# A three-stage decoder layer on eight cores: mask building, two vector steps and the last output units moved

## The diff under test

1. The seven level masks become one global set, `g["level_mask"]`, and GpSimd builds them in stage one, behind product N_KEYS + NT = 36. Stage three keeps its small statistics tiles `mv` and `small` in their space.
2. The high and low part of the recurrence's output move from n = H_MEAN + 40 to H_MEAN + 52 = 228, behind the split at n = 225.
3. The product of convolution and gate (L1049 before) moves out of `take` into `gate_conv` at r = 9 of the next unit. The masking of the two halo columns (L1043) moves out of `take` to the head of `convolve`, at r = 9.
4. The last two output units run by token half: unit 20 half 0, unit 21 half 0, unit 20 half 1, unit 21 half 1. `output_rows` is called after each half in all four output units, and the second split of unit 21 comes 6 steps earlier.
5. Units 14 and 16 get a third pair of raw buffers, the memory of head 6's keys (`k_raw`), free when head 7's scores begin. Units from 14 on are loaded three units ahead, and every load waits for the last unit in its own buffer.

```diff
@@ prefix, GpSimd @@
+            def level_masks():
+                for n, H in enumerate(LEVELS):
+                    nc.gpsimd.memset(g["level_mask"][n][:], 1.0).then_inc(masks_done, 1)
+                pool.wait_ge(masks_done, NL)
+                for n, H in enumerate(LEVELS):
+                    m = g["level_mask"][n][:].rearrange("p (b x) -> p b x", x=H)
+                    nc.gpsimd.affine_select(out=m, in_=m, compare_op=ALU.is_ge, fill=0.0, base=0,
+                                            pattern=[[-2 * H, C // (2 * H)], [0, H]], channel_multiplier=1).then_inc(masks_done, 1)
...
+                if n == N_KEYS + NT:
+                    level_masks()
@@ mixers @@
-                if n == H_MEAN + 40:
+                if n == H_MEAN + 52:
                     act.wait_ge(yb_done, 1)
                     high_y(0, yb, slice(0, HG))
...
             def convolve(n):
+                dve.wait_ge(unit_taken, position(U_U + n) + 1)
+                nc.vector.tensor_scalar(prod[:, :, 0:HALO], prod[:, :, 0:HALO], mask[:, NT:NT + 1], None, ALU.mult
+                                        ).then_inc(prod_step, 1)
...
+            def gate_conv(n):
+                dve.wait_ge(unit_taken, position(U_ZC + n) + 1)
+                dve.wait_ge(conv_step, CONV_STEPS * n + 2 * TAPS)
+                nc.vector.tensor_tensor(conv[:], conv[:], pre[:, :, 0:OWN], ALU.mult).then_inc(conv_step, 1)
...
+                if r == 9 and i and B_UNITS[(i - 1) % len(B_UNITS)] in (U_ZC, U_ZC + 1):
+                    gate_conv(B_UNITS[i - 1] - U_ZC)
...
-            for n, H in enumerate(LEVELS):
-                nc.gpsimd.memset(level_mask[n][:], 1.0).then_inc(masks_done, 1)
...
-                if n == H_MEAN + 40:
+                if n == H_MEAN + 52:
                     low_y(0, yb, slice(0, HG))
@@ attention_and_output @@
+LAST_TWO = (len(BANKS) - 2, len(BANKS) - 1)
+C_STEP[-4 * KD:] = [(n, half * KD + k) for half in range(2) for n in LAST_TWO for k in range(KD)]
+IN_KEYS = (C_UNITS.index(U_BRANCH) - 2, C_UNITS.index(U_BRANCH))
...
+        def home(i):
+            return 2 if i in PREFETCHED else 1 if i in IN_KEYS else 0
...
+                elif i == IN_KEYS[0]:
+                    sp.wait_ge(z_done, PER_HEAD * (HEADS - 1))
                 else:
-                    after(sp, w_lo_done[piece], i - 2 if i > PREFETCHED[0] else i - 1)
+                    after(sp, w_lo_done[piece], max(u for u in range(i) if home(u) == home(i)))
...
-                            if s == UNIT_START[i - 3 if i > PREFETCHED[0] else i - 2] + 3 + 4 * piece:
+                            if s == UNIT_START[i - 3 if i >= IN_KEYS[0] else i - 2] + 3 + 4 * piece:
                                 load_piece(i, piece)
...
-                        if s == UNIT_START[i] + 10 and i + 1 >= LATE:
+                        if s == UNIT_START[i] + (4 if i + 1 == len(C_UNITS) - 1 else 10) and i + 1 >= LATE:
                             split_second(i + 1)
                     bank, r = C_STEP[s]
-                    if r == 2 * BANKS[bank][3] - 1:
+                    if BANKS[bank][1] == "out" and r % KD == KD - 1:
+                        output_rows(bank, r // KD)
+                    elif r == 2 * BANKS[bank][3] - 1:
                         take(bank)
```

More of the change, by code:

```diff
@@ L779, in mixers @@
         conv = sb("conv", [P, 2, OWN])
-        level_mask = [sb(f"mask{n}", [P, C // 2]) for n in range(NL)]
+        level_mask = g["level_mask"]
         ones, eps, tables = sb("ones", [P, P]), sb("eps", [P, 1]), sb("tables", [P, 1])
@@ L1250 @@
 C_STEP = [(n, r) for n, bank in enumerate(BANKS) for r in range(2 * bank[3])]
+LAST_TWO = (len(BANKS) - 2, len(BANKS) - 1)
+C_STEP[-4 * KD:] = [(n, half * KD + k) for half in range(2) for n in LAST_TWO for k in range(KD)]
+OUT_ROWS = [(c, u) for c in range(D // UW - 2) for u in range(QBLK)] + [(c, u) for u in range(QBLK) for c in (D // UW - 2, D // UW - 1)]
 NSTEPS = len(C_STEP)
@@ L1318, in attention_and_output @@
         spare_loaded = [s_(f"spare_loaded{i}") for i in range(2)]
+        keys_raw_loaded = [s_(f"keys_raw_loaded{i}") for i in range(2)]
         set_up, later_made, fold_made = s_("set_up"), s_("later_made"), s_("fold_made")
@@ L1345, in attention_and_output @@
         spare_raw = dict(w, raw=[spare[:, p * PIECE:(p + 1) * PIECE] for p in range(2)])
+        keys_raw = dict(w, raw=[g["k_raw"][:, p * PIECE:(p + 1) * PIECE] for p in range(2)])
+        def home(i):
+            return 2 if i in PREFETCHED else 1 if i in IN_KEYS else 0
         def raw_of(i):
-            return spare_raw if i in PREFETCHED else w
+            return (w, keys_raw, spare_raw)[home(i)]
         def loaded(i, piece):
-            same = [u for u in range(2, i + 1) if (u in PREFETCHED) == (i in PREFETCHED)]
-            return (spare_loaded if i in PREFETCHED else w_loaded)[piece], 16 * len(same)
+            same = [u for u in range(2, i + 1) if home(u) == home(i)]
+            return (w_loaded, keys_raw_loaded, spare_loaded)[home(i)][piece], 16 * len(same)
         def bank_of(n, half):
@@ L1676, in take @@
                             low_merged(dve, pair)
-                elif kind == "out":
-                    for u in range(QBLK):
-                        output_rows(n, u)
             def output_rows(n, u):
@@ L1829, in build @@
              "ho_hi": sb("ho_hi", [P, KD, HALO + OWN], F32R), "ho_lo": sb("ho_lo", [P, KD, HALO + OWN], F32R)}
+        g["level_mask"] = [sb(f"level_mask{n}", [P, C // 2]) for n in range(NL)]
         g["out_stored"] = ctx.enter_context(nc.semaphore("out_stored"))
@@ L1832, in build @@
         g.update(q_hl=sb("q_hl", [P, HEADS, OWN], F32R), q_lh=sb("q_lh", [P, HEADS, OWN], F32R),
-                 y_bc=sb("y_bc", [P, 4, WB, OWN], F32R), za=sb("za", [P, WB, OWN]),
-                 k_hl=sb("k_hl0", [P, T], F32R), v_hl=sb("v_hl0", [P, NT, P], F32R))
+                 y_bc=sb("y_bc", [P, 4, WB, OWN], F32R), za=sb("za", [P, WB, OWN]))
+        with nc.sbuf_tensor("k_raw", [P, T], F32) as k_raw:
+            pass
+        g.update(k_raw=k_raw, k_hl=sb("k_hl0", [P, T], F32R), v_hl=sb("v_hl0", [P, NT, P], F32R))
         stage(mixers, g, w, par, w_all, scr)
```

31 lines of the change are left out of this document (11 added, 20 removed).

## The computation

```python
h = standardize(x) * (1 + scale) + shift
q_a, k_a, v_a, z_a, q_b, f_b, i_b, z_b, pre_c, post_c, u_c, z_c, g_a, g_b, g_c = split(h @ w_in)
o_a = stick_breaking(q_a, k_a, v_a)            # 8 heads x 64, strictly causal
y_a = o_a * silu(z_a)
o_b = hgrn2(silu(q_b), f_b, i_b)               # 4 heads, recurrence with a 128 x 128 state
y_b = rmsnorm(o_b) * w * silu(z_b)
y_c = post_c * short_conv(pre_c * u_c, w3) * silu(z_c)   # causal, three taps
merged = sum(sigmoid(g_m) * (y_m @ w_branch[m]) for m in (a, b, c))
out = standardize(alpha * x + (1 + gate) * (merged @ w_out)) * ln_g + ln_b
```

## Where the time went without the edit

| what | us |
|---|---|
| median of 3 runs | 833.6 (831.42 to 834.36) |
| profiled execution, its own time | 829.93 |
| its span, slowest core (core 3) | 828.2 |
| spans of the eight cores | 818.9 to 828.2 |
| TensorE busy | 752.8 (91%) |
| VectorE, ScalarE, GpSimd busy | 447.4, 318.4, 284.7 |

### One profiled run, no edit

How to read it: one execution, slowest core, us unless ns; L and a number is a source line. 1 busy time by engine, 2 the same in 40 slices (tenths; PEclk the granted TensorE clock), 3 DMA queues, 4 the chain that set the end, 5 groups by cost and what they waited for, 6 DMA issues and landing times. The chain is left out here.

```text
span 828.2 us, 13561 instructions; the slowest of 8 cores (818.9 to 828.2 us)
## 1 busy us (share of the span) xinstructions
PE 752.8 (91%) x5472; PEld 708.8 (86%) x5472; DVE 447.4 (54%) x623; ACT 318.4 (38%) x513; POOL 284.7 (34%) x272
## 2 busy tenths in 40 slices
PE   1677798999999999999999899897899999999984
PEld 1456688999999889998899899897899999999984
DVE  5686555332433340024300369939487987888586
ACT  3215225321212121121211332243387777777441
POOL 0342022210102130011300676734467677697111
PEclk9979899999999999999999999998999999999998
DMA  8772653684423010020100627493468594672671
GB/s 274 213 232 69 228 172 83 166 259 161 178 90 102 0 32 34 1 64 1 58 8 1 219 96 222 134 234 116 111 154 207 145 239 138 181 202 77 191 242 51
DMA packets 52846, 111.53 MB, mean 135 GB/s; under 512 B 4912, under 2 KB 26416, under 8 KB 51760
## 3 DMA queue, kind: packets, MB, share of 16 engines
q1 hardware_dynamic: 38960, 90.74, 37.8%
q10 hardware_dynamic: 13824, 19.93, 7.7%
HBM read 89.68 MB, written 18.87 MB: 131 GB/s over the span
## 5 line engine op out<-in xcount | busy, mean ns | idle before, releaser
L76 POOL TENSOR_TENSOR w_lo<-w_raw,w_hi 128x1024 fp32r<-128x1024 f32 x30 | 75.2, 2507 | 192.0 <-ACT w_hi L70 191.9
L84 PE MATMUL a_acc<-w_hi,a_hp_hi 128*128 128x256 f32 x448 | 128.8, 287 | 0.0
L84 PE MATMUL a_acc<-w_lo,a_hp_hi 128*128 128x256 f32 x448 | 126.7, 283 | 0.0
L84 PE MATMUL a_acc<-w_hi,a_hp_lo 128*128 128x256 f32 x448 | 126.7, 283 | 0.0
L84 PE MATMUL a_acc<-a_hp_hi,w_hi 128*128 128x512 f32 (+1 forms) x256 | 100.4, 392 | 4.5 <-POOL a_hp_lo L706 4.5
L84 PE MATMUL a_acc<-a_hp_lo,w_hi 128*128 128x512 f32 (+1 forms) x256 | 96.4, 377 | 0.0
L84 PE MATMUL a_acc<-a_hp_hi,w_lo 128*128 128x512 f32 (+1 forms) x256 | 96.0, 375 | 0.0
L1769 POOL TENSOR_TENSOR c_hit<-c_hit,c_left 128x512 f32<-128x512 f32 (+1 forms) x64 | 75.3, 1179 | 45.2 <-DVE c_left L1639 43.7
L70 ACT ACTIVATE w_hi<-w_raw 128x1024 fp32r<-128x1024 f32 x70 | 72.2, 1054 | 37.8 <-DMA w_raw<-in_w_all 18.7
L84 PE MATMUL b_acc<-ho_hi,w_hi 128*128 128x256 f32 (+1 forms) x256 | 76.2, 298 | 11.6 <-DVE w_lo L76 7.7
L84 PEld LDWEIGHTS a_acc<-w_hi,a_hp_hi 128*128 128x128 f32 x448 | 84.8, 189 | 0.0
(11 more groups left out here) (242 smaller groups left out, 1864.6 us busy)
## 6 DMA issues: line engine op xcount, KB each, us to landing
w_raw<-in_w_all SPq DMA_DIRECT2D x70, 512.0 KB, 5.5
a_arena<-in_x SPq DMA_DIRECT2D x16, 512.0 KB, 8.2
values<-a_ev ACTq DMA_DIRECT2D x32, 256.0 KB, 2.2
b_raw<-in_w_all SPq DMA_DIRECT2D x16, 512.0 KB, 4.7
keys<-a_ev ACTq DMA_DIRECT2D x24, 256.0 KB, 3.6
a_ev<-in_w_mod SPq DMA_DIRECT2D x11, 512.0 KB, 7.8
a_arena<-in_w_mod SPq DMA_DIRECT2D x8, 512.0 KB, 4.8
k_hl<-keys SPq DMA_DIRECT2D x8, 512.0 KB, 7.5
```

Source lines behind the costliest of these rows:

```text
L76: return engine.tensor_tensor(w["lo"][unit % 2][:, cols], w["raw"][place][:], w["hi"][unit % 2][:, cols].bitcast(F32), ALU.subtract)
L84: mm = nc.tensor.matmul(out, a, b, start=start and n == 0, stop=stop and n == 2)
```

## Expected

TensorE is full in stage one, so only its later gaps and tail can be won; VectorE with GpSimd paces stage two. Terms 5.3 - 1.6 + 0.8 + 1.0 = 5.5 us take 833.6 to 828.1 us, range 822.5 to 832.0.

## On the chip

The edit saved 0.68% of the run time.

The changed kernel takes **828.93 us** in the median (825.96 to 876.69, 15 runs), against 834.36 (831.26 to 894.21, 15 runs) for the kernel before on the same chip: ratio **0.9932, 95% interval 0.9903 to 0.9962**. (Medians here are over all runs, ratios over the undisturbed ones, so a median can stand higher than its ratio says.) The forecast was 828.1 with a range of 822.5 to 832.0. The profiled execution took 828.07 us.

What follows compares the result with a forecast made beforehand.

Steps and rivals of the forecast that it cites:

- The masks: Stage two, unit 3: moving masks to stage one ends its 1.35 us wait; with the gate product's move, unit 8 starts 3.8 us earlier.
- Level 0's join: Stage two, VectorE: the join, which ended at 485.71, would end near 478.2, 7.5 us earlier.
- the gaps ahead of levels: Stage two, TensorE: three small waits ahead of levels, 0.20, 0.41 and 0.41 us, would go, 1.0 us together.
- rival D: Stage one, 211 to 218 us: masks meet full work and the clock falls, price 9.6 us, 837.7 us; chance 0.05.
- Unit 8's wait: Start of unit 8, stage two: TensorE waits 1.6 us instead of 2.74, as GpSimd's half of the split holds VectorE's.
- The clock behind unit 8: Behind unit 8, stage two: after a wait of 1.6 us the clock doesn't fall, 1.5 us more won.
- Rival C: Stage two: masks did not hold the recurrence; unit 8 waits over 2.4 us, clock falls; 2.1 us won, 831.5; chance 0.15.
- Unit 14's wait: Start of unit 14, stage two: GpSimd's half of unit 15 comes first and holds VectorE's; wait 5.7 us, 1.6 us lost.
- rival A: Unit 14, stage two: VectorE comes first, wait 3.3 us, worth 2.4 us, 825.7 us in all; chance 0.22.
- The slow clock behind unit 14: Behind unit 14, stage two: the low clock's cost stays at 2.8 us, bounds 1.5 and 2.8.
- Unit 13: Unit 13, stage two: the moved halo mask (L1043) changes which instruction is held, worth 0.05 us.
- Third raw buffer and token halves: Stage three: unit 16's wait goes, 0.78 us (bounds 0 and 1.5); tail after the last matmul gains 1.0 us (0 and 2.0).

## Afterwards

### Why the prediction was right, and where it wasn't

**The masks, right.** No masks in stage two, unit 3's wait gone, two of three level gaps gone (one of 0.21 us is left on core 3). Counted from the start of stage two, unit 8 starts 3.6 us earlier in the median of the cores, where 3.8 were forecast (3.0 on core 3, which lost 1.5 us to the low clock at the stage's start). Level 0's join ended 5.4 us earlier instead of 7.5, but the later steps of the chain came within 1.0 us of the forecast: the third to sixth `k_left` start at 490.6, 500.3, 507.7 and 514.2, forecast 491.6, 499.5, 507.2 and 513.6. Too small was the price of the gaps themselves. A row's idle time leaves out what a stop costs by breaking the overlap of two matmuls: by the distance of their starts, the wait of 1.35 us cost 1.6, and at the gaps ahead of levels 1.6 us were won where 1.0 was taken, though one gap is left. Stage one paid nothing, so rival D did not occur: TensorE ran on through 211 to 218 us, and no core shows a gap there.

**Unit 8's wait, mis-sized: 2.4 us, not 1.6.** The step was "GpSimd's half 517.0 to 519.35, VectorE's half done at 520.45". TensorE came on time (518.95, when the later start of stage two on core 3, 0.33 us, is taken off). But GpSimd's half started 0.3 us late and took 2.81 us, not 2.35. That VectorE holds GpSimd as GpSimd holds VectorE is seen at unit 15 with the masks back: GpSimd's half takes 2.34 us where it comes first, and 3.2 to 3.3 where VectorE's came 0.15 to 0.21 us ahead. VectorE's half ended 0.76 us late, and that is the difference.

**The clock behind unit 8: right outcome, wrong reason.** I tied it to the size of the wait ("nearer to the 1.35 than to the 2.74"). Rival C said that over 2.4 us it falls. But it stayed up at 2.40 us on seven cores, and at 2.74 on six with the masks alone. Counted over all profiles whose program is the same up to unit 8:

| clock fell behind unit 8, on cores | wait of 2.74 us | wait of 2.40 us |
|---|---|---|
| masks in stage two | 14 of 16 | 5 of 8 |
| masks in stage one | 6 of 16 | 10 of 48 |

With the wait broken in three it fell on none of 16. So what goes before the wait, or the moment at which it comes, counts at least as much as its size. What exactly does, the runs don't settle.

**Unit 14's wait, right: 5.75 us for 5.7.** That the wait hangs on GpSimd's half of unit 15 getting in first is shown both ways. One sub-step did not happen: on core 3 the halo mask (0.12 us) and both L1035 got in before GpSimd's split, and only L1037 was held, 3.93 us against 3.82. So the two engines arrived not 0.4 but 0.12 us apart (0.11 to 0.28 over the cores). The chance of rival A should have been larger: with masks back in stage two, VectorE came first on four cores of eight, and with two raw buffers on two. The Trainium skill, page "SBUF — State Buffer", section "Who interferes with whom", says that the first to issue has the shared pair for the whole instruction; the trace agrees, with 3.30 us for a half that takes 1.22, and so does the hold that moved to `k_left`.

**The slow clock behind unit 14, left at its old size.** "I leave it at 2.8 us" was the step that failed most usefully. The wait grew by 1.75 us on core 3, but gave most of it back, since the spell of low clock begins inside it: it covered 3.6 us of matmuls, against 6.2 before, worth 2.6 x 0.45 = 1.2 us. So the part that I priced at a loss of 1.6 cost about 0.6 there.

**Unit 13, left out.** I gave the moved halo mask 0.05 us. The wait's median over the cores went from 0.88 to 0.21 us (0.92 to 0.16 on core 3). How much of that the change made is not shown: with the halo mask moved the median lies between 0.2 and 0.7 us by kernel, with it back in `take` at 0.55.

**Sum for core 3.** TensorE's instructions of stage two are the same 944 in the same order in both kernels, so I compare the distances of their starts. Won: units 2 and 3 2.5 us, the gaps ahead of levels 1.6, unit 8's wait 0.35 and the clock behind it 1.2, unit 13 0.8, the clock behind unit 14 1.15. Lost: unit 14's wait 1.75, the low clock at the stage's start 1.5. That is 7.6 - 3.25 = 4.35 us, and its stage two is 132.35 - 127.97 = 4.4 shorter. Forecast were 3.7. So the 4.4 come close partly by luck. No step of the forecast had unit 2's wait (0.9 us; it went on core 3 and is still there on cores 0, 2 and 5), unit 13's, or the low clock at the stage's start, and they nearly cancel. Of the steps it had, unit 8's wait was too large by 0.8 us, and the gaps ahead of levels and the clock at unit 14 were too small by 0.6 and 1.2.

**Third raw buffer and token halves, right.** The wait at unit 16 is gone. Before, four cores of eight had one there, 0.36 to 0.78 us, so core 3's 0.78 was the largest and not the typical one. Stage three is 0.5 us shorter in the median, which is inside the scatter of that stage. The tail gained 0.9 for 1.0, with the hold on the instruction that was named, 1.40 - 0.42 = 1.0 us.

### What to carry to other kernels

Work that has no deadline, such as building constants, belongs where its engine is idle and the bounding engine is full: 6.8 us of GpSimd at the head of a stage were worth 3.5 to 5 us, and cost nothing elsewhere. Before you price a wait, look at where the low clock behind it begins: a long wait hides part of it, so 2.1 us taken off the wait gave 1.0 on the core shown, while a wait split in two with matmuls between, and 0.5 us shorter in all, kept the clock up and gave 2.5 us more. When you count what a gap costs, take the distance of the starts around it and not the idle time alone. Where two engines share a port, changing the order at one place pays only if nothing in the deadline's chain stands next in line: at unit 14 it did, at unit 8 it moved the hold to `k_left`.

### What the hardware showed that I had not expected

Behind the same wait of 2.74 us the clock fell on 14 of 16 cores with the masks in stage two and on 6 of 16 without them. GpSimd's half of a split takes 2.34 to 3.48 us beside a busy VectorE, so the hold works both ways. And one program on eight cores resolves a race of 0.06 to 0.2 us differently from core to core: 5.75 us of wait on four of them, 3.3 to 3.7 on the others.
